# Latent-attention preparation: the next tile's squares and head sums placed ahead of the previous tile's root and norm

**Profile.** One profiled execution on the slowest core, in us unless ns is written; L12 is line 12 of the kernel. 1 busy time (PEld: TensorE's weight loads), 2 busy tenths in 40 slices (PEclk: granted clock), 3 DMA queues, 4 the chain that ended last, 5 costly groups with the idle time before them and its releaser, 6 DMA issues.

```text
span 1128.1 us, 14055 instructions
## 1 busy us (share of the span) xinstructions
PE 934.3 (83%) x5625; PEld 497.8 (44%) x5625; DVE 372.4 (33%) x924; ACT 289.5 (26%) x684; POOL 50.2 (4%) x63
## 2 busy tenths in 40 slices
PE   5999984968879789963989996897998963999994
PEld 1455642746635455532323325454545532333324
DVE  0422003747547650051111112364663151111112
ACT  1421021232425550041101111222663141101110
POOL 0400000000000000102000002000000102000002
PEclk8999996978879899985999997898799985999997
DMA  9999996442447401317599987106000316599925
GB/s 385 427 425 413 410 418 288 167 170 97 183 189 273 175 1 56 112 57 278 230 415 424 424 346 292 54 1 233 0 1 1 112 57 276 224 421 425 421 119 187
DMA packets 36339, 258.99 MB, mean 230 GB/s; under 512 B 3408, under 2 KB 3552, under 8 KB 21424
## 3 DMA queue, kind: packets, MB, share of 16 engines
q1 hardware_dynamic: 20448, 198.27, 43.8%
q0 software_dynamic: 12224, 47.01, 10.5%
q10 hardware_dynamic: 3600, 12.78, 2.8%
HBM read 203.17 MB, written 54.87 MB: 229 GB/s over the span
## 4 chain that ended last, share of the span: by engine, by line
PE 68%; DVE 12%; DMA 8%; ACT 6%; issue 3%; another core or an unknown queue 1%; POOL 1%; SPq 0%; DVEq 0%; POOLq 0%; ACTq 0%
PE ps L474 20%; PE ps L586 13%; PE ps L608 8%; PE ps L828 6%; DMA U<-expert_rows 3%; PE ps L488 3%; PE ps L661 2%; PE ps L570 2%; DMA ring<-w_in 2%; PE ps L513 2%; PE ps L747 2%; PE ps L438 2%; PE ps L495 1%; DVE U L1538 1%; ACT U L936 1%
## 5 line engine op out<-in xcount | busy, mean ns | idle before, releaser
L586 PE MATMUL ps<-ring,U 128*32 128x512 f32 x1200 | 166.3, 592 | 0.0
L474 PE MATMUL ps<-U,ring 128*128 128x384 f32 x320 | 105.1, 487 | 2.7 <-DVE U L1317 1.4
L608 PE MATMUL ps<-ring,U 128*32 128x512 f32 x672 | 85.7, 594 | 0.0
L586 PEld LDWEIGHTS ps<-ring,U 128*32 128x32 f32 x1200 | 47.5, 110 | 85.3 <-issue 84.7
L474 PEld LDWEIGHTS ps<-U,ring 128*128 128x128 f32 x320 | 60.0, 189 | 47.4 <-issue 4.2
L586 PE MATMUL ps<-hT,U 128*32 128x512 f32 x168 | 73.1, 592 | 0.0
L586 PE MATMUL ps<-U 128*32 128x512 f32 x168 | 73.1, 592 | 0.0
L828 PE MATMUL ps<-ring,hT 128*128 128x384 f32 x192 | 66.0, 504 | 5.7 <-ACT hT L906 4.9
L474 PE MATMUL ps<-hT,ring 128*128 128x384 f32 x208 | 68.6, 488 | 1.0 <-issue 1.0
L570 PE MATMUL ps<-small,U 128*128 128x128 f32 x192 | 30.8, 312 | 45.4 <-DMA U<-expert_rows 43.4
L438 PE MATMUL ps<-ring,cond_w 128*32 128x384 f32 x512 | 55.8, 559 | 14.1 <-ACT cond_w L883 8.7
(11 more groups left out here) (250 smaller groups left out, 1323.0 us busy)
## 6 DMA issues: line engine op xcount, KB each, us to landing
ring<-w_in SPq DMA_DIRECT2D x102, 1536.0 KB, 11.4
expert_rows<-U POOLq DMA_DIRECT2D x16, 2048.0 KB, 77.6
U<-expert_rows SPq DMA_DIRECT2D x24, 512.0 KB, 6.9
expert_rows<-U ACTq DMA_DIRECT2D x24, 512.0 KB, 9.5
hT<-w_in SPq DMA_DIRECT2D x6, 1536.0 KB, 12.3
U<-w_in SPq DMA_DIRECT2D x6, 1536.0 KB, 15.9
small<-small_in SPq DMA_DIRECT2D x1, 3147.5 KB, 34.2
xT<-x_in SPq DMA_DIRECT2D x1, 1536.0 KB, 16.7
```

The source lines that it names most:

```text
L474: ins = mm(out, lhs(k), rhs(k), start=(k == 0), stop=(k == n - 1))
L586: ins = mm(ps[q:q + 32, r, :], xgT[:, r, P * k + q:P * k + q + 32], w[e][:, c:c + 512], start=(k == 0), stop=(k == DC - 1))
L608: ins = mm(ps[q:q + 32, 6 + h, :], actT_of[i % NR][:, P * j + q:P * j + q + 32], w[e][:, c:c + 512], start=(j == 0), stop=(j == 1))
```

**Timings so far.**

| what | value |
|---|---|
| median of 3 runs | 1129.84 us (1129.41 to 1129.93) |
| profiled execution | 1129.93 us, span 1128.1 us |
| TensorE busy | 934.3 us (83% of the span) |
| VectorE busy | 372.4 us (33%) |
| ScalarE busy | 289.5 us (26%) |
| chain that ended last | PE 68%, DVE 12%, DMA 8%, ACT 6%, issue 3% |
| mean granted TensorE clock | 0.911 of full speed |

**Task.**

```python
def mla_queries(q_lat, p):
    q = split_heads(rms_norm(q_lat, p['q_a_norm']) @ p['w_q_b'], MLA_HEADS)
    return rms_norm(q, p['q_norm'])

def mla_keys_values(ckv, kpe, p):
    kv = split_heads(ckv @ p['w_kv_b'], MLA_HEADS)
    k_nope, v = jnp.split(kv, (MLA_NOPE,), axis=-1)
    k_pe = jnp.broadcast_to(kpe[:, :, None, :], k_nope.shape[:-1] + (MLA_ROPE,))
    k = rms_norm(jnp.concatenate([k_nope, k_pe], axis=-1), p['k_norm'])
    return k, v

# in even_mixer, for the latent tokens
q = rope_tail(q, MLA_ROPE, row, col)
k = rope_tail(k, MLA_ROPE, row, col)
```

**Change tried.** In both engines' loops the block that handles tile k now stands ahead of the block that handles tile k-1. On ScalarE the squares and copies of tile k come before the root of tile k-1; on VectorE the head sums of tile k (with the copy and square of the rotary key part) come before the norm and rotation of tile k-1. TensorE's order, the buffers, the semaphores and the instructions themselves are the same.

```diff
--- before.py
+++ after.py
@@ -1125,9 +1125,6 @@
 
             by_head = lambda ap, n: ap.rearrange("p (h n) -> p h n", h=n)
             for k in range(N_PREP + 1):
-                v = k - 1
-                if k:
-                    qk_root(v, mss[v % 2], QM, QM ** -0.5 if v < NT else 1.0)
                 if k < N_PREP:
                     s, x, sq = k - NT, mkt[k % 2], msq[k % 2]
                     for hh in range(2):
@@ -1143,6 +1140,9 @@
                             emptied_by(act.copy(by_head(mv3[:, KSLOT[s], 256 * hh:256 * hh + 256], 4), b3[:, :, NOPE:P]))
                     act.wait_ge(S["free_act"], emptied[index[("qkv", k, 1)]][1])
                     act.sem_inc(S["qt_copied"], 1)
+                v = k - 1
+                if k:
+                    qk_root(v, mss[v % 2], QM, QM ** -0.5 if v < NT else 1.0)
                 late_rows("mla", k)
                 if k:
                     for hh in range(2):
@@ -1590,14 +1590,6 @@
 
             rot = lambda n, t, w: sm(n)[:, w * (t - 1):w * t]
             for k in range(N_PREP + 1):
-                if k:
-                    v = k - 1
-                    s = v - NT
-                    t = v if s < 0 else s
-                    on = t in (1, 2)
-                    qk_norm(v, cut(mkt[v % 2], HM), HM, QM, sm("q_norm" if s < 0 else "k_norm"), mss[v % 2], cut(msq[v % 2], HM),
-                            rot("cos_e", t, ROPE) if on else None, rot("sin_e", t, ROPE) if on else None, NOPE)
-                    dve.sem_inc(S["qk_ready"], 1)
                 if k < N_PREP:
                     s, x, sq = k - NT, cut(mkt[k % 2], HM), cut(msq[k % 2], HM)
                     if s >= 0:
@@ -1608,6 +1600,14 @@
                         link(tt(sq[:, :, NOPE:QM], over(kpe, HM), over(kpe, HM), MUL))
                     dve.wait_ge(S["qt_copied"], k + 1)
                     sum_heads(mss[k % 2], sq)
+                if k:
+                    v = k - 1
+                    s = v - NT
+                    t = v if s < 0 else s
+                    on = t in (1, 2)
+                    qk_norm(v, cut(mkt[v % 2], HM), HM, QM, sm("q_norm" if s < 0 else "k_norm"), mss[v % 2], cut(msq[v % 2], HM),
+                            rot("cos_e", t, ROPE) if on else None, rot("sin_e", t, ROPE) if on else None, NOPE)
+                    dve.sem_inc(S["qk_ready"], 1)
             attention("mla", HM, m_att, oTm3)
             modulation(2)
             residual(0, 2, "out")
```

**Predicted.** It took the chain of waits through VectorE's norm, TensorE's transposes and ScalarE's copies as the bound. Delays of 3.9 + 1.6 + 9.7 = 15.2 us, rounded down to 14.9, led to 1144.8 us, range 1140.5 to 1150.

**Effect.** The kernel now needs 1.6% more time.

| what | before | changed |
|---|---|---|
| median | 1127.2 us (6 runs) | 1143.41 us (6 runs) |
| ratio, 95% interval | | 1.0162 [1.0121, 1.0203] |
| profiled execution | 1129.93 us, span 1128.1 us | 1145.72 us, span 1143.9 us |
| mean granted TensorE clock | 0.911 | 0.900 |

What follows compares the result with a forecast made beforehand.

Steps and rivals of the forecast that it cites:

- the side: Whole kernel: slower by 1.3%, with chance 0.96 for slower, 0.02 for same and 0.02 for faster.
- The step: MLA preparation, one rotated tile: copies, sums, rotated norm and hand-overs in series, 8.65 us for 6.2, +2.4 us a step.
- the predicted chain: One step: transposes to end of copies 3.9 us less 0.2 root, sums 0.95, hand-over 0.1, norm 3.8, 0.1 to transposes.
- The sum of the order of waits: MLA preparation: 3.9 + 1.6 + 9.7 = 15.2 us, rounded down to 14.9, all passed on to MLA attention.
- The steps of tiles 2 to 5: Norms 2 to 5 in MLA preparation: four steps pay the added 2.4 us in full, 9.7 us.
- slack in the last step: Last step of MLA preparation: its slack rounds the sum from 15.2 down to 14.9 us.
- The delay of norm 0: Norm 0 on VectorE, begun at 340.37, waits for tile 1's sums, which end at 344.30: +3.9 us.
- that of the next step: Step to norm 1: had slack on TensorE and pays about 1.6 us.
- The term that was mis-sized: TensorE in MLA preparation: emptier, it may be granted a clock below 0.99, a further 0 to 4 us.
- The rival that did not come: Projections and norms overlap across tiles, TensorE's 38 us busy sets the steps: about 1127 us; same 0.02, faster 0.02.

**Why the prediction was right on the side and the range, and where one term was too small.**

**Main cause.** The changed kernel was 16 us slower in the first comparison and 24 us in a later one. The MLA preparation handles seven tiles in a loop over TensorE, ScalarE and VectorE. The change puts the norm and rotation of tile k-1 on VectorE behind the head sums of tile k, and those need ScalarE's copies of tile k, which need a projection that TensorE starts only after the transposes of tile k-2. What had run side by side became one chain. With the change and nothing else different, the stretch from the last state product's input to the first MLA score grew from 50.7 to 76.1 us. With TensorE kept busy by a few extra matmuls, so that its clock stayed at 1.00, it took 66.1 us (the whole kernel 1139.6 us, against 1145.7 without them on the same chip and 1122.1 before): 15.4 us are the order of waits, and the other 10.0 us are matmuls at a lower granted clock, 0.81 over the steps. Of these 10.0 us 0.4 lie ahead of the first extra matmul, so holding the clock up in the steps accounts for about 9.5.

**The step.** The prediction put a rotated step, followed through copies, sums and norm from one group of transposes to the next, at 8.65 us for 6.2. With the clock held up it was 8.75 us for tiles 2, 4 and 5, and for tile 3, which is not rotated, 7.2 for 4.7. In the changed kernel itself one rotated step, at a clock of 0.98, took 8.75 us, and the others 10.0 to 11.1 us. VectorE's sums follow the last copy within 0.2 us, and reciprocal and norm follow the sums at once, as the predicted chain has it.

**The sum of the order of waits.** Predicted 15.2 us, rounded to 14.9; measured 15.4 us with the clock up. The steps of tiles 2 to 5 were put at 9.7 us and gave 10.0. The 0.3 us taken off for slack in the last step did not show: that step took 4.8 us in both. The split of the first two terms was off. The delay of norm 0 was taken as 3.9 us and that of the next step as 1.6. The transposes of tile 0 came 2.2 us later (16.5 us into the stretch instead of 14.3) and the next step took 3.2 us more (9.4 for 6.2): before, the norm of tile 0 had ended at 342.56 us and its transposes started at 344.30 us, behind TensorE's own work, so part of the first delay found slack there. Together the two are 5.4 us against 5.5.

**The term that was mis-sized.** The prediction allowed a further 0 to 4 us for a lower clock and put nothing for it into its time. It cost 10.0 us. Its own step gives the idle time: 6.2 us less 1.4 us idle are 4.8 us of work, and in a step of 8.65 us these leave 3.9 us idle ahead of the transposes of a rotated tile, where it had been 1.4 us at a clock of 1.00. The profile after shows 3.5 to 4.0 us of idle, and groups of eight transposes at 1.94 us instead of 1.08. These matmuls lie on the new chain, as do the projections behind them, so a slow one lengthens the step. The largest single share, 3.3 of the 10.0 us, fell in the step of the last tile, whose norm was ready before TensorE came to it: after 3.96 us of idle it was granted 0.50, and the step took 8.1 us for 4.8. The two durations of the transposes belong to the two levels of the clock, 1.2 and 2.4 GHz. The Trainium skill, TensorE: Matmul & The Clock Gate, "HAM oscillation — how this bites in real kernels", describes TensorE falling back to the half clock when it idles between short groups of matmuls; this case agrees, with 0.81 granted where TensorE idled and 1.00 with the idle time filled.

**The measured time.** That 1143.4 us lay so near the predicted 1144.8 is in part luck, as two errors offset each other: the clock's 10.0 us were missing, and the base was some 8 us high. The stretch alone says +25 us; the first comparison said +16 us (1143.4 against 1127.2), a later one, with 14 executions of before, +24 us (1145.7 against 1122.1). In the profiles the difference sits ahead of the change: over eight of them the stretch began between 317.0 and 330.0 us, latest in the only profile of before, where VectorE waited 12.5 us for the DMAs that clear the expert rows. From the first score to the end all eight took 746 to 749 us, so nothing was given back later. The base of 1129.84 us, to which the predicted 14.9 us were added, came from three executions of 1129.4 to 1129.9 us; three more in the same comparison took 1121.8 to 1125.0 us, and later ones 1114.7 to 1130.7 us, with medians of 1121.9 and 1122.1. With the stretch and the end as profiled, an execution of 1122.1 us would begin the stretch at about 322 us, an estimate from these numbers; the seven other profiles have 317.0 to 321.7. That the longer executions of before all held the wait for the clearing DMAs is argued from one profile, not shown.

**The rival that did not come.** The prediction's other way out was that the reordering would let projections and norms of different tiles overlap more, near 1127 us; it had no sum behind that time. With VectorE's order alone the kernel took 1141.7 us and with ScalarE's alone 1136.8 us, against 1121.9: each by itself makes the norm wait for the next tile's copies. With the clock held up, ScalarE's order alone cost 11.7 us of the stretch, and the sums ahead of the norm added 3.7 us. The root that the change took off the path is one instruction of 0.21 us. The Trainium skill, PSUM — Partial Sum Buffer, "Engine vs sequencer instructions", says that the queues of ScalarE and VectorE are strictly first in, first out. The trace with VectorE's order alone agrees: VectorE stood idle 3.9 us ahead of the sums of tile 3, and the norm of tile 2, whose root was ready at 347.60 us, began only behind them at 352.04.

**What to carry to other kernels.**

In a pipeline over several in-order engines, the work of the next item should stand ahead of the current one's only if its inputs are ready by then: follow the loop from one group of transposes to the next and count what has become serial. Then ask what the longer step does to TensorE: the same work spread over more time can lose the clock, as here (0.81 for 1.00), and the matmuls of the chain itself then run slower. Judge a change of 1% by its own stretch in the trace, from one fixed instruction to another, as parts that it never touches can move by as much.

**What the runs showed of the hardware that was not expected.**

- Extra matmuls whose results nobody uses, added to the changed kernel, shortened the stretch: 5 of 128x384 (3.5 us of TensorE) in each rotated step and 2 in two others took it from 76.1 to 66.1 us. The whole kernel's median fell by 6.0 us, with overlapping intervals.
- The size of such a filling matters: with 8 instead of 5, and 4 instead of 2, the stretch was 72.4 us at the same full clock, as the transposes of a rotated tile then waited 1.6 us for it.
- One f32 matmul call of 128x384 appears as two records; eight such calls took 5.43 us at the full clock, 0.68 us each.
- The clock did not fall in every step of the changed kernel. Eight transposes after 3.48 us of idle took 1.08 us, those after 3.74 to 3.96 us took 1.94 us. The length of the idle time alone does not sort the steps, though: with ScalarE's order alone a group after 3.17 us of idle took 1.94 us, and with VectorE's order alone one after 3.69 us took 1.08 us, with slow projections behind it (3.31 us for four instead of 1.89). What decides it in a single step stays open.
